# First norm of a decoder layer: vectors as on-chip rows spread by TensorE, second sublayer's input on VectorE

## The diff under test

The five vectors are no longer loaded for each tile. Once, at the start of the stage, 58 rows of 512 values are loaded into `vrows` (six halves of gate 1, shift 2 and scale 2, each for the prompt and the eight sequences, then the halves of gain and bias). A row is spread over the tokens by a product whose stationary operand is a column of the identity, repeated (for the sample tile: columns picked by sequence, made once in `qT`), into PSUM in an otherwise free place. VectorE copies the gate from PSUM to `h2` ahead of the product with y, takes gain, bias, scale and shift from PSUM, and makes `h2` itself with two instructions; GpSimd does none of it. The index and value tiles `i16` and `w16` lose their second buffer to make room.

```diff
--- before.py
+++ after.py
@@ -803,8 +803,9 @@
     gate = fresh("gate", [P, 2, PT])
     eidr = fresh("eidr", [P, 2, PT], I32)
     gater = fresh("gater", [P, 2, PT])
-    i16 = fresh("i16", [P, 2, 2 * PH, TOPK], U32)
-    w16 = fresh("w16", [P, 2, 2 * PH, TOPK])
+    i16 = fresh("i16", [P, 2 * PH, TOPK], U32)
+    w16 = fresh("w16", [P, 2 * PH, TOPK])
+    vrows = fresh("vrows", [P, 512])
     kTp = fresh("kTp", [P, 2, N])
     skT = fresh("skT", [P, 2, PK])
     causal = fresh("causal", [P, P])
@@ -921,6 +922,9 @@
     s_kvu = sem("s_kvu")
     z_ga, t_ga, b_ht, b_ev, b_mul = (sem(f"{k}") for k in ("z_ga", "t_ga", "b_ht", "b_ev", "b_mul"))
     b_sp = [sem(f"b_sp{i}") for i in range(3)]
+    z_v, u_bc, u_gd, u_sel = (sem(k) for k in ("z_v", "u_bc", "u_gd", "u_sel"))
+    seqsel = qT[:, :, :].rearrange("p a b -> p (a b)")
+    VR = 6 * (1 + NB) + 4
     PAIRS = LATE // 2
     is_raw = lambda e: e >= PAIRS // 2 and e % 2 == 1
     is_silu = lambda e: e >= PAIRS // 2 and e % 2 == 0
@@ -1046,6 +1050,12 @@
             for dst, name in ((causal, "causal"), (fold2, "fold"), (iota16, "iota16")):
                 sp.dma_start(dst[:, :], a[name]).then_inc(z_in, 16)
             sp.dma_start(skT[:, :, :], a["sub_keys_t"]).then_inc(z_in, 16)
+            for i in range(6):
+                lo = (1 + NB) * i
+                sp.dma_start(vrows[lo:lo + 1 + NB, :], dap(mod_d, G1 * D + 512 * i, [[6 * D, 1 + NB], [1, 512]])).then_inc(z_v, 16)
+            for i, name in enumerate(("ln1_g", "ln1_b")):
+                lo = 6 * (1 + NB) + 2 * i
+                sp.dma_start(vrows[lo:lo + 2, :], dap(a[name], 0, [[512, 2], [1, 512]])).then_inc(z_v, 16)
             sp.dma_start(ptab[:, :], dap(a["page_table"], 0, [[0, P], [1, NB * PAGES]])).then_inc(z_in, 16)
 
             def mixed(dst, j, t, s):
@@ -1090,14 +1100,6 @@
 
             def vectors(t):
                 r = rowsof(t)
-                for j, name in enumerate(("ln1_g", "ln1_b")):
-                    sp.dma_start(vec[0:r, j, :], dap(a[name], 0, [[0, r], [1, D]])).then_inc(u_vec, 16)
-                for j, m in ((2, G1), (3, SH2), (4, SC2)):
-                    if t < TILES:
-                        sp.dma_start(vec[:, j, :], dap(mod_d, m * D, [[0, P], [1, D]])).then_inc(u_vec, 16)
-                    else:
-                        for b in range(NB):
-                            sp.dma_start(vec[NS * b:NS * b + NS, j, :], dap(mod_d, (1 + b) * 6 * D + m * D, [[0, NS], [1, D]])).then_inc(u_vec, 16)
                 src = dap(a["x_prompt"], P * t * D, [[D, P], [1, D]]) if t < TILES else dap(a["x_sample"], 0, [[D, ST], [1, D]])
                 sp.dma_start(x1[0:r, :], src).then_inc(u_x, 16)
 
@@ -1210,15 +1212,6 @@
                                                  in_offset=bass.IndirectOffsetOnAxis(ids, 0)).then_inc(e_uv[j % RING], 16)
 
             def step(kind, t, k):
-                if kind == "norm" and k == 0:
-                    r = rowsof(t)
-                    pool.wait_ge(u_vec, 80 * (t + 1) if t < TILES else 80 * TILES + 16 * 26)
-                    c.step(nc.gpsimd.tensor_scalar(vec[0:r, 4, :], vec[0:r, 4, :], 1.0, None, ALU.add), u_one)
-                if kind == "norm" and k == 3:
-                    r = rowsof(t)
-                    pool.wait_ge(u_xn, t + 1)
-                    c.step(nc.gpsimd.tensor_tensor(h2[0:r, :], x1[0:r, :], vec[0:r, 4, :], ALU.mult))
-                    c.step(nc.gpsimd.tensor_tensor(h2[0:r, :], h2[0:r, :], vec[0:r, 3, :], ALU.add), u_h2)
                 if kind == "sset" and t == 0:
                     pool.wait_ge(u_top, 16 * TILES)
                     pool.wait_ge(u_xst, 16 * TILES)
@@ -1321,6 +1314,35 @@
                     lhs = mgt[:, k, :] if t < TILES else mgS[:, k, :]
                     last = nc.tensor.matmul(SPAN(0, P * c, P * c + P, r), lhs, w[:, k, :], start=k == 0, stop=k == KD - 1)
                 last.then_inc(w_use, 1)
+
+            def spread_row(t, j, b0):
+                r = rowsof(t)
+                for half in range(2):
+                    if j >= 3:
+                        row = 6 * (1 + NB) + 2 * (j - 3) + half
+                        lhs = ident[0:VR, row:row + 1].to_broadcast([VR, r])
+                    elif t < TILES:
+                        row = (1 + NB) * (2 * j + half)
+                        lhs = ident[0:VR, row:row + 1].to_broadcast([VR, P])
+                    else:
+                        pe.wait_ge(u_sel, 1)
+                        lhs = seqsel[0:VR, ST * (2 * j + half):ST * (2 * j + half) + ST]
+                    last = nc.tensor.matmul(SPAN(b0, 512 * half, 512 * half + 512, r), lhs, vrows[0:VR, :], start=True, stop=True)
+                last.then_inc(u_bc, 1)
+
+            def norm_rows(t, k):
+                if k == 0:
+                    if t == 0:
+                        pe.wait_ge(z_v, 16 * 8)
+                    spread_row(t, 0, 2)
+                    spread_row(t, 3, 4)
+                elif k == 1:
+                    pe.wait_ge(u_yr, t + 1)
+                    spread_row(t, 2, 0)
+                    spread_row(t, 4, 2)
+                elif k == 3:
+                    pe.wait_ge(u_gd, t + 1)
+                    spread_row(t, 1, 4)
 
             def flip_rows(t):
                 r = rowsof(t)
@@ -1409,6 +1431,8 @@
                     late(k)
                 elif kind == "y":
                     project(t, k)
+                elif kind == "norm":
+                    norm_rows(t, k)
                 elif kind == "flip":
                     flip_rows(t)
                 elif kind == "query":
@@ -1683,9 +1707,10 @@
                 x, y = x1[0:r, :], SPAN(0, 0, D, r)
                 if k == 0:
                     dve.wait_ge(u_x, 16 * (t + 1))
-                    dve.wait_ge(u_vec, 80 * (t + 1) if t < TILES else 80 * TILES + 16 * 26)
                     dve.wait_ge(w_use, use_at[("y", t, KD - 1)] + 1)
-                    c.step(nc.vector.tensor_tensor(y, y, vec[0:r, 2, :], ALU.mult))
+                    dve.wait_ge(u_bc, 5 * t + 1)
+                    c.step(nc.vector.tensor_copy(h2[0:r, :], SPAN(2, 0, D, r)))
+                    c.step(nc.vector.tensor_tensor(y, y, h2[0:r, :], ALU.mult))
                     c.step(nc.vector.scalar_tensor_tensor(x, x, ALPHA, y, ALU.mult, ALU.add), u_yr)
                 elif k == 1:
                     for j in range(2):
@@ -1695,10 +1720,15 @@
                     c.step(nc.vector.reciprocal(mv[0:r, 2:3], mv[0:r, 2:3]), u_var)
                 elif k == 2:
                     dve.wait_ge(u_std, t + 1)
+                    dve.wait_ge(u_bc, 5 * t + 2)
                     c.step(nc.vector.tensor_scalar(x, x, mv[0:r, 0:1], mv[0:r, 3:4], ALU.subtract, ALU.mult))
-                    c.step(nc.vector.tensor_tensor(x, x, vec[0:r, 0, :], ALU.mult))
+                    c.step(nc.vector.tensor_tensor(x, x, SPAN(4, 0, D, r), ALU.mult), u_gd)
                 else:
-                    c.step(nc.vector.tensor_tensor(x, x, vec[0:r, 1, :], ALU.add), u_xn)
+                    dve.wait_ge(u_bc, 5 * t + 4)
+                    c.step(nc.vector.tensor_tensor(x, x, SPAN(2, 0, D, r), ALU.add), u_xn)
+                    c.step(nc.vector.scalar_tensor_tensor(h2[0:r, :], SPAN(0, 0, D, r), 1.0, x, ALU.add, ALU.mult))
+                    dve.wait_ge(u_bc, 5 * t + 5)
+                    c.step(nc.vector.tensor_tensor(h2[0:r, :], h2[0:r, :], SPAN(4, 0, D, r), ALU.add), u_h2)
 
             def top16(vals, idx, src):
                 c.step(nc.vector.max(vals[:, 0:8], src))
@@ -1708,9 +1738,8 @@
                 c.step(nc.vector.max_index(idx[:, 8:16], vals[:, 8:16], pk[:, :]), u_top)
 
             def best_pairs(t, h):
-                i = t % 2
-                val = w16[:, i, 2 * h:2 * h + 2, :]
-                c.step(nc.vector.tensor_copy(i16f[:, 2 * h:2 * h + 2, :], i16[:, i, 2 * h:2 * h + 2, :]))
+                val = w16[:, 2 * h:2 * h + 2, :]
+                c.step(nc.vector.tensor_copy(i16f[:, 2 * h:2 * h + 2, :], i16[:, 2 * h:2 * h + 2, :]))
                 shape = [P, TOPK, TOPK]
                 c.step(nc.vector.tensor_tensor(cand[:, h, :].rearrange("p (a b) -> p a b", b=TOPK),
                                                val[:, 0, :].unsqueeze(2).to_broadcast(shape), val[:, 1, :].unsqueeze(1).to_broadcast(shape), ALU.add))
@@ -1820,18 +1849,22 @@
                         add_bias(H * t + 2 * k + 1)
                     if k in (4, 6):
                         merge(2 * t + (k - 4) // 2)
+                elif kind == "y" and t == TILES and k == KD - 1:
+                    rows = ident[0:VR, 0:6 * (1 + NB)].rearrange("p (j c) -> p j c", c=1 + NB)[:, :, 1:1 + NB]
+                    c.step(nc.vector.tensor_copy(seqsel[0:VR, 0:6 * ST].rearrange("p (j b i) -> p j b i", b=NB, i=NS),
+                                                 rows.unsqueeze(3).to_broadcast([VR, 6, NB, NS])), u_sel)
                 elif kind == "norm":
                     norm(t, k)
```

(4 more changed lines are left out.)

## The computation

```python
def layer_norm(x, g, b):
    mu = xf.mean(-1, keepdims=True)
    var = jnp.square(xf - mu).mean(-1, keepdims=True)
    return (xf - mu) * lax.rsqrt(var + LN_EPS) * g + b

mod = jax.nn.silu(c) @ w_ada + b_ada
sh1, sc1, g1, sh2, sc2, g2 = jnp.split(mod[:, None, :], 6, axis=-1)
...
merged = jax.nn.sigmoid(gate_a) * oa + jax.nn.sigmoid(gate_b) * ob
x = layer_norm(ALPHA * x + g1 * (merged @ w_out), ln1_g, ln1_b)
h2 = x * (1 + sc2) + sh2
x = layer_norm(ALPHA * x + g2 * peer_ffn(h2, w_peer_q, peer_sub_keys, peer_u, peer_v), ln2_g, ln2_b)
```

## Baseline

| | |
|---|---|
| time, median of 3 runs | 2723.3 us (2721.16 to 2727.19) |
| profiled execution: time, span | 2742.65 us, 2740.9 us |
| TensorE busy | 1922.4 us (70%) |
| VectorE busy | 1447.8 us (53%) |
| GpSimd busy | 717.6 us (26%) |
| ScalarE busy | 579.5 us (21%) |
| granted TensorE clock, mean | 0.809 |
| DMA | 811.06 MB, mean 296 GB/s over the span |
| queue of the gathers | 589.48 MB, 54.1% of 16 engines |
| queue of SyncE and ScalarE loads and stores | 198.71 MB, 21.0% |
| chain that ended last, largest parts | gathers `uv` 11%, value products L1252 7%, L1299 6%, weight chunks `wr` 4% |
| one 128x1024 tensor_tensor or scalar_tensor_tensor on VectorE | 1.23 us |
| first product of the norm starts (tiles 0, 1, sample) | 687.6, 1105.1, 2481.3 us |

### Profiler output for the unedited kernel

One profiled execution on the slowest core, in us unless ns is written; L12 is line 12 of the kernel. 1 busy time (PEld: TensorE's weight loads), 2 busy tenths in 40 slices (PEclk: granted clock), 3 DMA queues, 4 the chain that ended last, 5 costly groups with the idle time before them and its releaser, 6 DMA issues.

```text
span 2740.9 us, 26167 instructions
## 1 busy us (share of the span) xinstructions
PE 1922.4 (70%) x8208; PEld 1039.3 (38%) x8208; DVE 1447.8 (53%) x2953; ACT 579.5 (21%) x1903; POOL 717.6 (26%) x625
## 2 busy tenths in 40 slices
PE   5999996886697965766566665576752465777765
PEld 2877533555563423431133421143420121444511
DVE  1001116552453446687755796855892598425464
ACT  1010001111113543222332122422221111212131
POOL 0000002210003222524235343234341223224242
PEclk8999995775898987876788987788886787666689
DMA  8337301125658989999999999899996899899897
GB/s 312 141 143 278 108 20 41 42 74 181 186 158 318 356 331 368 383 396 397 351 376 419 394 408 413 335 370 420 392 389 234 315 344 351 346 337 407 329 368 304
DMA packets 213307, 811.06 MB, mean 296 GB/s; under 512 B 29706, under 2 KB 94058, under 8 KB 140211
## 3 DMA queue, kind: packets, MB, share of 16 engines
q0 software_dynamic: 81280, 589.48, 54.1%
q1 hardware_dynamic: 119954, 198.71, 21.0%
q10 hardware_dynamic: 11936, 21.22, 2.6%
HBM read 785.02 MB, written 26.66 MB: 296 GB/s over the span
## 4 chain that ended last, share of the span: by engine, by line
DMA 24%; PE 21%; DVE 14%; issue 8%; SPq 6%; ACT 1%; POOL 1%; ACTq 1%; DVEq 0%; POOLq 0%
DMA uv<-in_peer_uv,eidr 11%; PE PS L1252 7%; PE PS L1299 6%; DMA wr<-in_w_oq 4%; PE PS L1341 3%; DVE uv L1634 2%; DMA vec<-mod_d 2%; DMA kvr<-in_cache_kt 2%; SPq L1142 2%; PE PS L1322 2%; DMA uv<-in_peer_uv,eid 1%; PE PS L1392 1%; SPq L1148 1%; DMA qbt<-mix_d 1%; SPq L1156 1%
## 5 line engine op out<-in xcount | busy, mean ns | idle before, releaser
L1252 PE MATMUL PS<-uv,dg 128*32 128x512 f32 x2176 | 737.9, 761 | 426.5 <-ACT dg L1475 385.4
L1634 DVE CUSTOM_DVE_ANT_0 uv<-uv,h2r 128x1024 f32<-128x1024 f32 x544 | 676.5, 1243 | 496.3 <-DMA uv<-in_peer_uv,eidr 426.6
L1209 POOL DMA_INDIRECT uv<-in_peer_uv,eidr x512 | 572.8, 1119 | 1303.7 <-PE PS L1252 1060.9
L1252 PEld LDWEIGHTS PS<-uv,dg 128*32 128x32 f32 x2176 | 193.1, 127 | 841.8 <-ACT dg L1475 525.5
L1463 ACT ACTIVATE acts<-dots 128x2 f32<-128x2 f32 x272 | 55.2, 203 | 1179.8 <-DVE dots L1634 1153.5
L1341 PEld LDWEIGHTS PS<-h2T,wr 128*128 128x128 f32 x1280 | 171.3, 215 | 64.5 <-issue 61.2
L1299 PE MATMUL PS<-htb,wr 128*128 128x416 f32 x512 | 184.5, 516 | 0.0
L1341 PE MATMUL PS<-h2T,wr 128*128 128x128 f32 (+1 forms) x1280 | 182.5, 301 | 1.1 <-ACT h2T L1550 1.1
L416 PE MATMUL PS<-hT,wb 128*128 128x272 f32 (+1 forms) x672 | 158.0, 397 | 12.6 <-PEq L134 12.6
L1475 ACT ACTIVATE dg<-fold,wts 128x32 f32<-128x32 f32 x544 | 140.7, 305 | 0.0
L416 PEld LDWEIGHTS PS<-hT,wb 128*128 128x128 f32 (+1 forms) x672 | 119.6, 179 | 53.8 <-issue 19.5
(11 more groups left out here) (265 smaller groups left out, 2036.4 us busy)
## 6 DMA issues: line engine op xcount, KB each, us to landing
wr<-in_w_oq SPq DMA_DIRECT2D x120, 512.0 KB, 11.9
wb<-in_w_in SPq DMA_DIRECT2D x15, 2048.0 KB, 10.3
w_ada_p<-in_w_ada POOLq DMA_DIRECT2D x16, 1024.0 KB, 8.0
wr<-in_w_late SPq DMA_DIRECT2D x32, 512.0 KB, 4.7
w_ada_b<-in_w_ada SPq DMA_DIRECT2D x8, 1024.0 KB, 22.8
h2r<-h_d ACTq DMA_DIRECT2D x32, 256.0 KB, 10.6
uv<-in_peer_uv,eidr POOLq DMA_INDIRECT x512, 12.4
kvr<-in_cache_kt SPq DMA_DIRECT2D x64, 128.0 KB
```

Source lines behind the costliest of these rows:

```text
L1209: nc.gpsimd.indirect_dma_start(out=uv[j % RING][:, :], out_offset=None, in_=table, in_offset=bass.IndirectOffsetOnAxis(ids, 0)).then_inc(e ...
L1252: mm = nc.tensor.matmul(PS[ST * g:ST * g + ST, at:at + 512], dg[:, j % DR, :], uv[j % RING][:, D + 512 * half:D + 512 * half + 512], start ...
L1634: c.step(nc.vector.tensor_tensor_reduce(out=uv[j % RING][:, 0:D], in0=uv[j % RING][:, 0:D], in1=h2r[:, q // HT % 2, g % 2, :], scale=1.0, ...
```

## Expected

From 1060 us on the DMA engines were taken as the bound. Terms -19 - 3 - 7.7 + 6.6 + 3 = -20 us gave 2703 us, 8 in 10 between 2688 and 2718 us; faster 0.80, same 0.12, slower 0.08.

## Timing with the edit

The kernel now needs 1.2% less time.

| | before | changed |
|---|---|---|
| median | 2725.24 us (4 runs, 2721.16 to 2736.14) | 2697.03 us (4 runs, 2686.80 to 2701.36) |
| ratio, 95% interval | | 0.9884 [0.9857, 0.9911] |
| profiled span | 2740.9 us | 2695.2 us |
| DMA traffic | 811.06 MB | 800.05 MB |
| GpSimd busy | 717.6 us | 651.1 us |

The kernel is 1.2% faster. The two profiled spans differ by 45.6 us, more than the medians: the execution of before that was profiled took 2742.65 us, 17 us above the median of its runs.

What follows compares the result with a forecast made beforehand.

Steps and rivals of the forecast that it cites:

- 6.3 us of traffic a tile, all on the path: Tiles 1 to 3: dropping 2.62 MB of vectors per tile at 418 GB/s saves 3 x 6.3 = 19 us, engines being full.
- the stall of TensorE: Tile 1: vectors queue ahead of the weight chunk TensorE awaits, 23.38 us, and this stall stops the gathers.
- The term for tile 0: Tile 0, loads removed: TensorE's 5.5 us wait for a weight chunk goes.
- that for the sample tile: Sample tile: few bytes, but 24 load issues of 8.81 us ahead of its chunks go; 3 us saved.
- The costs: New work: eight loads 3.5 us; tile 0's first spread row 1.9 and copy 1.2 us; later tiles 3 us altogether.
- GpSimd's share: VectorE's dot products, slower while GpSimd multiplied, may give a little more gain; no size given.
- The way to a slower kernel: Each norm: TensorE waits twice for VectorE, spread rows (48 us) delay products freeing gather buffers; about 2748 us; slower 0.08.

## Looking back

### Why the prediction was right in direction and short in size

The forecast was 20 us less: 27.5 us for the loads that go (19 in tiles 1 to 3, 5.5 in tile 0, 3 in the sample tile), and 7.4 us for the new work. The kernel became 28 us faster by the medians and 32 us by the ratio: the loads were worth 39.5 us and the new work cost 7.9 us.

**The main cause: the traffic of the spread-out vectors.** The old kernel loaded five vectors, each repeated over 128 partitions, for each prompt tile: 2.62 MB a tile, 11 MB in all (811.06 against 800.05 MB). With just these loads put back into the changed kernel, unread by anything, the time went from 0.9884 to 1.0029 of the old kernel's, 39.5 us (30 to 49). So the loads are all of the gain. Stretch by stretch the traces place 19 us of this in tiles 1 to 3, as much as the bytes come to, and 8 us in tile 0. The rest, some 12 us in the middle of the interval, they don't place.

**The step "6.3 us of traffic a tile, all on the path" was right.** It was the size of one transfer, 2.62 MB, over the 418 GB/s at which the engines ran while the vectors travelled. Around the norms of tiles 1 to 3 the loads made the run 6.9, 5.8 and 6.0 us longer (means of two profiles with them and three without). Timed with the loads back in those three tiles alone, the kernel took 2719.15 us against 2696.23 us; the difference of the ratios is 23 us, give or take 12, for 19 us forecast. It is the stretches and not the timing that show the size.

**That the stall of TensorE was the way the traffic reached the end, by stopping the gathers, did not hold.** In tile 1 TensorE's weight load did wait 23.38 us for a chunk (its products 22.5 us), and this wait is gone. But the transfers of the gathers went on during it. In 8 us out of that wait, before (DMA queues: packets, MB, share of the 16 engines; q0 carries the gathers, q1 the loads of SyncE's queue):

```profile
q0 software_dynamic: 308, 2.22, 66.9%
q1 hardware_dynamic: 306, 1.12, 35.1%
```

GpSimd issued no gather in these 8 us, yet those issued before kept two thirds of the engines busy to the end of the wait (2.22 and 2.23 MB in the two stretches of 8 us from 1072 us on). SyncE's queue got one third, 140 GB/s. At that rate the vectors' 2.62 MB hold back the chunk behind them for about 19 us (an estimate from these rows), where they cost the full engines 6.3 us. That is why a long stall stood for a small cost. With the loads moved three chunks later in the queue TensorE waited 28.9 us for chunks instead of 64.2 us, and the time stayed at 1.0000 [0.9975, 1.0025] of the old one. Where the DMA share is 1.02, the bytes count, and the order hardly does. The Trainium skill, "DMA: Bandwidth & Descriptors", section "Issuing engines are not separate DMA queues", says that transfers started by different engines run on the same 16 DMA engines and interleave. The trace agrees: the gathers, started by GpSimd, and SyncE's loads share the engines in the two lines above.

**The term for tile 0 was too small, and that for the sample tile perhaps.** Tile 0's wait for a chunk, 5.5 us, was taken as what the loads cost there. They cost 8.1 us: from the first output product to the transposed `h2` the changed kernel took 38.0 us, and 46.1 us with the loads back. Of this 4.95 us is the wait; the rest, some 3 us, is that TensorE came out of it at a granted clock of 0.50 (1.2 GHz), with 25 products in 5.30 us, where 57 took 6.60 us later on. Here a wait of TensorE on the path cost its length and the slow start behind it. About half of it could be had without taking the loads out: in the old kernel with the loads three chunks later the same stretch took 37.0 us, against 41.2 us. The sample tile's 3 us may have been as much as 11: with its loads alone put back the kernel took 2704.19 us, by the ratios 11 us more than the changed kernel (0.9924 against 0.9884), but the intervals reach from 0 to 22 us. 19, 8 and 11 us make 38, near the 39.5 measured; the first two are seen in the traces, the third isn't. Taken the other way round it comes out smaller: with all loads back the ratio was 1.0029, with those of tiles 1 to 3 alone 0.9979. The 0.0050 between them, 14 us give or take 9, hold tile 0's 8 us and leave about 5 us for the sample tile.

**The costs came out right as a sum by luck, and wrong one by one.** Forecast: 3.5 us for eight small loads, 3.1 us for a spread row and the copy in tile 0, 2.2 us back from GpSimd, 3 us for the later tiles, 7.4 us in all. Measured as the kernel with all the loads back against the old one: 7.9 us (2 to 14). The parts: the eight loads were issued in 0.25 to 0.35 us each, 2.7 us. In tile 0 the new way of computing cost 4.9 us (46.1 against 41.2 us with the same loads), where 3.1 less 2.2 were forecast. The two parts seen make 7.6 us; by the middle of the interval that leaves almost nothing of the 3 us put down for the later tiles. What was missing in tile 0 is that VectorE waited 2.87 and 0.94 us for later spread rows. The rows after VectorE's first result ran at a granted clock of 0.50 (1.2 GHz), after a wait of 2.22 us, and took 3.53 us each against 1.85 us at full clock. The forecast of 1.9 us for a row was met by two errors that cancelled. It was read from value products of another form, at a granted clock of 0.50: eight of them took 3.84 us there, and take 1.91 us at full clock. A spread row's passes cost twice as much as those at the same clock (3.70 us for eight).

**GpSimd's share was nothing that can be measured.** The prediction left it as a little more. In the old trace nine dot products of VectorE, all beside GpSimd's work on `h2` or the scale, are long, together by 10.0 us. The first two, in tile 1, in the timeline of before, with GpSimd's rows:

```profile
1125.20 3.38 POOL L1220 TENSOR_TENSOR h<-x,vec 128x1024 f32<-128x1024 f32 x1 [1.66 <-DVE x L1701]
1128.66 3.21 POOL L1221 TENSOR_TENSOR h<-h,vec 128x1024 f32<-128x1024 f32 x1
```

```profile
1127.58 2.08 DVE L1634 CUSTOM_DVE_ANT_0 uv<-uv,h2r 128x1024 f32<-128x1024 f32 x1 [1.19 <-DMA uv<-in_peer_uv,eidr]
...
1130.54 2.40 DVE L1634 CUSTOM_DVE_ANT_0 uv<-uv,h2r 128x1024 f32<-128x1024 f32 x1 [0.87 <-DMA uv<-in_peer_uv,eidr]
```

Both engines lose: a dot product takes 1.23 us elsewhere, and GpSimd's product 2.34 us in tile 0, where no dot product runs. The Trainium skill, "SBUF — State Buffer", section "SBUF: two separate sides", says that a VectorE operation with two inputs in SBUF and a GpSimd operation that reads SBUF take one pair of ports in turns; the trace agrees, in that both grow. With `h2` made by VectorE and the loads as before, no dot product was long, and the time was 0.9985 [0.9960, 1.0010] of the old one: VectorE waits for gathers at these places ("1.19 <-DMA uv" above), and the lost time comes out of that wait. The exception is tile 0, where the move is worth 2.3 us (38.9 against 41.2 us).

**The way to a slower kernel did not come.** It was that TensorE's waits for VectorE and its five rows a tile would hold back the value products, 48 us. The rows did take 55.8 us of TensorE, but the new computing costs 7.9 us altogether: in the beats TensorE has idle time before its products anyway (419.6 us in all before the value products of the changed kernel).

**What stays open.** What the loads of the sample tile cost (0 to 22 us by one comparison, about 5 by another). What the lost second buffers of `i16` and `w16` cost: they are part of the 7.9 us and were not measured alone. And some 8 us of the gap between the two first traces are no effect of the change: from dot product 112 to 128 the first profile of the changed kernel took 49.5 us, its second 57.5, and the kernel before 57.5.

### What to carry to other kernels

Where the DMA share of a stretch is 1.0, price a load by its bytes over the rate in that stretch, and take a vector repeated over the partitions at its repeated size; an engine's wait behind the load is the same cost seen again, not a second one, and here another order in the queue gave back nothing that could be measured (7 us at most). In tile 0, where no gathers fill the engines before and after, the order was worth 4.2 us. Work moved onto an engine that waits for DMA is nearly free there, but in a stretch without that wait count the whole chain between the engines, and take TensorE's prices from rows at the granted clock that the trace shows there. To price one suspect, put it alone back into the changed kernel: that told the gain from the costs, which the net result mixes.

### What the hardware showed beyond what was expected

- The same row spread by TensorE took 1.85 us at a granted clock of 1.00 and 3.53 us at 0.50; between the two TensorE had waited 2.22 us.
- Loads of one vector to all 128 partitions did not lower the rate of the full engines: 418 GB/s with them among the gathers, 419 GB/s with gathers and weight chunks alone.
- With gathers and SyncE's loads both waiting to be carried, the gathers got 2.22 MB and SyncE's queue 1.12 MB in 8 us. In that stretch a chunk of SyncE's queue had to wait until a third of the engines had carried what stood ahead of it.
- One profiled execution can mislead: the profiles of two variants of the old kernel were 30.6 and 18.6 us shorter than its own, with timed ratios of 1.0000 and 0.9985. Single stretches around the norms agreed within 1 us between the two profiles of the changed kernel (51.9 and 51.4, 103.2 and 102.8, 98.7 and 98.8 us), though a kernel that differs from it in the sample tile alone took 102.4 us in the last one, while the stretch from dot product 416 to 512 differed by 12 us (358.8 and 347.1 us).
- After a wait of 4.95 us TensorE took up work at 1.2 GHz (granted clock 0.50 in the next 5.30 us), so that the wait cost about 8 us on the path.
